# A hybrid GDN/attention/S5 layer on eight cores: a new written order of the mixing steps

## The chip, the cores and the metric

One Trainium2 chip, all eight cores, one launch. Every core computes 64 of the 512 tokens of the output; no core talks to another. The metric is the device time in microseconds of the slowest core.

## The reference

One layer of a hybrid trunk in float32, 512 tokens of width 1024:

```python
h = rmsnorm(x, norm1_g)
proj = h @ w_in                                   # 1024 x 2408, split into 13 parts
o_a = gated_deltanet(a_q, a_k, a_v, a_z, a_a, a_b, ...)   # GDN: 4 heads of 64, chunks of 64
o_b = moba_attention(m_q, m_k, m_v)               # 4 heads of 64
o_c = mla_attention(c_q, c_kv, c_kr, ..., cos, sin)  # 4 heads, a rotated key shared by the heads
o_d = s5_ssm(s_u, ...)                            # 16 groups, complex linear scan, GLU
x = x + concatenate([o_a, o_b, o_c, o_d]) @ w_out
h = rmsnorm(x, norm2_g)
gate, val = split(causal_dwconv(h @ ffn_w_up, ffn_conv_w), 2)   # 1024 -> 2 x 2816
x = x + (silu(gate) * val) @ ffn_w_down
out = rmsnorm(x, final_norm_g)
```

In GDN every chunk needs a triangular inverse; the state then goes from chunk to chunk. In S5 the inputs are rotated, scanned with real decays, and rotated back.

## The kernel before

Each core holds a frame of the 512 tokens that end with its own 64 and computes on it what its own tokens need; queries, outputs and the FFN are on 66 tokens (64 and a halo of 2).

**The order of work is a list.** `ORDER` holds (step, argument) pairs. Every engine walks through the whole list and does its own share of each step, waiting on semaphores; nothing is reordered when the kernel runs. The steps that matter here:

- `proj`/`evac` of a tile: products of the frame with a part of w_in, and the copy out of PSUM. Tiles take two PSUM banks in turn, so each waits for the copy of the tile two places before. `uA`, `uB`, `su` feed S5; `mk0`, `mk1`, `zm` MoBA (and GDN's gate); `cq`, `css`, `kvss`, `cqn`, `mlaq`, `mlak0/1`, `mlavA/B` MLA; `bt`, `lt0..3` are transposes for S5.
- GDN, for two pairs p of heads: `gkk, gkq, gv`, then the block inverse in six levels (`m1`, `m2`; from level 1 on `m1` begins with transposes that ScalarE copies back), `yt`, `guw`, `gpt`, seven state products `rec.p.c` (each needs VectorE's update of the state before), and `gws, gfin, gout, gfac, gouT`. VectorE ends a pair in line 1570, which writes `mix[:, p]` and raises `late_dve[p]` to `MIXED`.
- S5: `z` (block states), `horner` (GpSimd), `bu` (inputs, VectorE rotates them, GpSimd adds), `scan` (VectorE: two scans, line 1602, and four products, line 1605; GpSimd adds), `y`, `gelu`, `glu`.
- Attention, for eight heads u (0 to 3 MoBA, 4 to 7 MLA): `score`, `diag` (softmax factor), `pt` (transposed weights), `pv`; after every second head ScalarE writes `mix[:, 2 + u // 2]`.
- `out k`: the product of one row block of w_out with `mix`, summed in PSUM over all eight.

In the version before, `ORDER` is made by functions: the two GDN pairs side by side as the main line (`chain`, `side_by_side`), and the list `FILL` plus the attention steps spread over it by the shares in `PACE` (`woven`). S5's `scan` is one step. The shared key of MLA is rotated by VectorE at the end of `evac mlaq` into a scratch tile and head 0's rows of `k96` (lines 1460 to 1462), and GpSimd copies it to heads 1 to 3.

**Weights** come in units of 128 x 4096 floats on SyncE's queue, in order: six of w_in, two of w_out (`U_OUT0`), then 17 of the FFN (`up` and `down` in turns). Each unit has a slot, and the queue stops at the first unit whose slot is still in use. The first eight go round a ring of three slots. FFN units take nine slots in a written order: S5's tables, S5's buffer, a ring slot, three slots in GDN's buffers, the frame, and two ring slots:

```python
FFN_SLOTS = [S_S5, S_S5BUF, U_LATE % RING, S_GDN, S_GDN + 1, S_GDN + 2, S_FRAME, U_OUT0 % RING,
             (U_OUT0 + 1) % RING]
...
first = {S_FRAME: [(pv_done, 2 * H)], S_S5: [(y_ps, 1)], S_S5BUF: [(y_ps, 1)]}
first.update({S_GDN + n: [(late_dve[p], MIXED) for p in range(PAIRS)] for n in range(3)})
```

So the first two FFN units wait for S5's `y`, the third for `mlavB` and `glu`, the next three for both GDN pairs, then one for the last `pv` and two for `out` steps. From the tenth on, a unit waits until the FFN has used the unit that lies in its slot. In the FFN TensorE does 11 `up` groups (products with 66 tokens) and 6 `down` parts (512 wide), in the order of the units.

Of the kernel before, what the change touches and what calls it, by code (L numbers as in the profile page):

```python
# [23 lines left out]
RING = 3  # L24
# [10 lines left out]
H = 4  # L35
# [26 lines left out]
MIX_ORDER = [6, 7, 2, 3, 4, 5, 0, 1]  # L62
# [4 lines left out]
FILL = ["bt", "lt0", "lt1", "lt2", "lt3", "uA", "uB", "z 0", "mk0", "z 1", "mk1", "su", "cq", "horner 0", "bu 0",  # L67
        "css", "zm", "bu 1", "kvss", "cqn 0", "scan 0", "mlaq", "mlak0", "mlak1", "y 0", "gelu 0",
        "mlavA", "mlavB", "glu 0", "glu 1", "score 0", "score 1", "diag 0", "score 2", "diag 1"]
LEAD = 0  # L70
PACE = (0.0, 0.114, 0.339, 0.424, 0.552, 0.625, 0.714, 0.803, 1.0)
# [154 lines left out]
def hybrid_core(nc, a):  # L226

    ctx = ExitStack()
    with ctx:
# [3 lines left out]
        def sem(name):  # L233
            return ctx.enter_context(nc.semaphore(name))
# [126 lines left out]
        gain = rstd  # L361
        y_sb = gkv[:].rearrange("p j t -> p (j t)")[:, JF * OWN:JF * OWN + L]
# [5 lines left out]
        FFN_SLOTS = [S_S5, S_S5BUF, U_LATE % RING, S_GDN, S_GDN + 1, S_GDN + 2, S_FRAME, U_OUT0 % RING,  # L368
# [4 lines left out]
        def bank(b, n=L, at=0):  # L373
# [44 lines left out]
         magz_ready) = (sem(n) for n in (  # L418
# [3 lines left out]
            "glu_gate", "s5_mixed", "scan_decay"))  # L422
# [75 lines left out]
        def steps(plan):  # L498

            out = []  # L500
            for name in plan:
                out += [(name.split()[0], int(name.split()[1]))] if " " in name else tile(name)
            return out

        def chain(p):
            levels = [(s, (p, l)) for l in range(1, LEVELS) for s in ("m1", "m2")]
            return ([("gkk", p), ("gkq", p), ("gv", p), ("m1", (p, 0))] + levels + [("yt", p), ("guw", p), ("gpt", p)]
                    + [("rec", (p, c)) for c in range(NCH - 1)] + [("gws", p), ("gfin", p), ("gout", p), ("gfac", p), ("gouT", p)])

        def woven(main, fill):  # L510

            out, n = [], 0
            for m, step in enumerate(main):
                out.append(step)
                part, rest = divmod((m + 1) / len(main) * (len(PACE) - 1), 1)
                part = int(part)
                share = PACE[part] + rest * (PACE[min(part + 1, len(PACE) - 1)] - PACE[part])
                upto = round(len(fill) * share)
                out += fill[n:upto]
                n = upto  # L520
            return out

        def side_by_side(first, second):
            out = []
            for m in range(max(len(first), len(second))):
                out += first[m:m + 1] + second[m:m + 1]
            return out

# [6 lines left out]
        c0, c1 = chain(0), chain(1)  # L535
        ORDER += [c0[0]] + tile("ckv")[5:] + [("silu", "k1"), ("silu", "v1")] + tile("mvA")[:3] + [c0[1]]
        ORDER += tile("mvA")[3:] + [c0[2], ("s5pow", 0), ("gnorm", 1)] + tile("mvB")[:3] + [c0[3]] + tile("mvB")[3:5]
        ORDER += [("gates", 1)] + tile("mvB")[5:]
        fill = steps(FILL)
        for u in range(2 * H):  # L540
            fill += [("pt", u)]
            if u:
                fill += [("pv", u - 1)]
            if u == 1:
                fill += [("out", MIX_ORDER.index(6)), ("out", MIX_ORDER.index(7))]
            if u > 1 and u % 2:
                fill += [("out", MIX_ORDER.index(2 + u // 2 - 1))]
            if u + 3 < 2 * H:
                fill += [("score", u + 3)]
            if u + 2 < 2 * H:  # L550
                fill += [("diag", u + 2)]
# [1274 lines left out]
```

## Time and profile before

| | |
|---|---|
| median of 3 runs | 341.06 us (337.29 to 345.22) |
| profiled execution, time | 339.2 us |
| its span, slowest core (6) | 337.4 us |
| spans of the eight cores | 328.8 to 337.4 us |
| TensorE busy | 293.2 us (87%) |
| VectorE, ScalarE, GpSimd busy | 140.3, 111.7, 56.5 us |
| read from HBM by one core | 56.03 MB |

The rows below are of core 6 unless a row's group says otherwise; times count from the start of its span. A matmul in float32 shows as two instructions, and the ends of neighbouring matmuls overlap, so the time from start to start tells what one costs. An idle time stands in square brackets with the engine that ended it; "issue" names no engine, and a wait for a DMA can stand so.

### The profile page before, as it was taken

To read this page: it belongs to the slowest core of one execution; us is meant where nothing else is said; L and a number is where in the kernel's file an instruction comes from. 1 tells how busy PE (TensorE), PEld (TensorE's weight loads), DVE (VectorE), ACT (ScalarE), POOL (GpSimd) and SP (SyncE) were. 2 spreads that over 40 slices of the span, in tenths; PEclk is the share of its full clock that TensorE was granted. 3 is DMA by queue.
4 is the path that set the end of the run, shared out by engine and by line. 5 is a ranking of instruction groups with operands and counts; after the bars stand their busy time and mean duration, and the time that the engine had idled before them with its cause. 6 is when DMAs were issued, how large, how long until landed. Compare 5 with 4: busy or idle time off the path is not lost.

```text
span 337.4 us, 8972 instructions; the slowest of 8 cores (328.8 to 337.4 us)
## 1 busy us (share of the span) xinstructions
PE 293.2 (87%) x3988; PEld 212.9 (63%) x3988; DVE 140.3 (42%) x354; ACT 111.7 (33%) x243; POOL 56.5 (17%) x120
## 2 busy tenths in 40 slices
PE   5899999989989999999999299999895577969693
PEld 2344644667778865768996274776885557747470
DVE  1788659613542126532316914434223322334231
ACT  2524943843420301223436328324131201121113
POOL 9310293197010000000705320000000000000000
PEclk9599999999979999999999969599997979999799
DMA  6999352250000015001607007950699999999931
GB/s 118 324 347 317 131 193 57 68 183 2 0 2 2 2 68 183 2 2 33 219 2 253 0 0 229 323 231 3 223 313 327 334 319 328 355 355 340 355 163 31
DMA packets 6405, 56.85 MB, mean 168 GB/s; under 512 B 864, under 2 KB 864, under 8 KB 2912
## 3 DMA queue, kind: packets, MB, share of 16 engines
q1 hardware_dynamic: 6368, 56.30, 51.0%
q8 instruction: 31, 0.51, 0.6%
q14 instruction: 6, 0.05, 0.1%
HBM read 56.03 MB, written 0.26 MB: 167 GB/s over the span
## 4 chain that ended last, share of the span: by engine, by line
PE 75%; DVE 8%; issue 7%; ACT 5%; DMA 2%; POOL 1%; SPq 0%; DVEq 0%; ACTq 0%; POOLq 0%
PE ps L643 71%; PE ps L748 3%; DMA hT<-frame 2%; DVE q L1457 1%; DVE arena L1508 1%; DVE arena L1605 1%; DVE arena L1602 1%; ACT L1056 1%; DVE magz L1661 0%; PE ps L714 0%; DVE gkv L1340 0%; DVE arena L1595 0%; DVE arena L1503 0%; POOL arena L1780 0%; POOL arena L1786 0%
## 5 line engine op out<-in xcount | busy, mean ns | idle before, releaser
L643 PE MATMUL ps<-hT,ring 128*64 128x66 f32 (+2 forms) x432 | 74.2, 350 | 3.1 <-DMA ring<-weights 2.2
L643 PEld LDWEIGHTS ps<-hT,ring 128*64 128x64 f32 (+1 forms) x432 | 35.6, 154 | 32.8 <-issue 25.6
L643 PEld LDWEIGHTS ps<-arena 128*64 128x64 f32 (+1 forms) x828 | 35.2, 146 | 18.2 <-issue 11.0
L643 PE MATMUL ps<-arena 128*64 128x64 f32 (+1 forms) x828 | 40.3, 235 | 6.6 <-DVE gkv L1547 6.6
L643 PE MATMUL ps<-ring,hT 128*128 128x256 f32 x128 | 30.4, 386 | 0.0
L1310 ACT ACTIVATE magz<-const,vec 128x64 f32<-128x64 f32 x44 | 11.7, 336 | 49.2 <-DVE const L1655 49.2
L1528 DVE TENSOR_TENSOR arena<-ps,const 128x512 f32<-128x512 f32 x12 | 8.3, 692 | 44.5 <-PE ps L643 44.5
L643 PEld LDWEIGHTS ps<-ring,hT 128*128 128x128 f32 x128 | 23.6, 190 | 5.0 <-issue 1.7
L643 PE MATMUL ps<-mok,arena 128*64 128x66 f32 x640 | 21.5, 226 | 5.7 <-issue 5.6
L1063 ACT ACTIVATE arena<-ps 64x512 f32<-64x512 f32 x24 | 14.1, 589 | 34.6 <-PE ps L748 34.3
L643 PEld LDWEIGHTS ps<-mok,arena 128*64 128x64 f32 x640 | 21.0, 141 | 6.8 <-issue 6.5
L1655 DVE TENSOR_TENSOR const<-ps,gate 128x264 f32<-128x264 f32 x11 | 4.8, 432 | 47.3 <-PE ps L643 40.6
L1661 DVE SCALAR_TENSOR_TENSOR magz<-const,vec,magz 128x64 f32<-128x64 f32 x88 | 18.2, 280 | 13.3 <-ACT magz L1310 13.3
L643 PE MATMUL ps<-mok,ring 128*64 128x66 f32 x384 | 13.8, 237 | 4.1 <-issue 4.1
L643 PEld LDWEIGHTS ps<-mok,ring 128*64 128x64 f32 x384 | 13.7, 152 | 5.2 <-issue 5.2
L748 PE MATMUL ps<-const,arena 128*64 128x128 f32 x96 | 13.4, 286 | 0.9 <-DVE arena L1537 0.6
L748 PEld LDWEIGHTS ps<-const,arena 128*64 128x64 f32 x96 | 10.7, 116 | 4.1 <-issue 2.7
L643 PE MATMUL ps<-arena,gkv 128*64 128x512 f32 x48 | 13.2, 683 | 0.0
L1757 POOL MEMSET arena<- 128x528 f32 x1 | 0.5, 537 | 63.6 <-ACT su L1140 63.6
L1537 DVE TENSOR_TENSOR arena<-arena,ps 128x512 f32<-128x512 f32 x10 | 6.9, 686 | 9.9 <-PE ps L643 9.9
L1277 ACT ACTIVATE hT<-ps,smx 66x512 f32<-66x512 f32 x8 | 5.5, 683 | 15.6 <-DVE smx L1628 15.6
L1627 DVE TENSOR_REDUCE smx<-ps 66x1 f32<-66x512 f32 x8 | 5.5, 686 | 12.1 <-PE ps L643 12.1
(292 smaller groups left out, 440.6 us busy)
## 6 DMA issues: line engine op xcount, KB each, us to landing
ring<-weights SPq DMA_DIRECT2D x11, 2048.0 KB, 21.0
arena<-weights SPq DMA_DIRECT2D x8, 2048.0 KB, 28.3
hT<-weights SPq DMA_DIRECT2D x2, 2048.0 KB, 32.1
hT<-frame SPq DMA_DIRECT2D x8, 256.0 KB, 8.2
ring<-weights SPq DMA_DIRECT2D x4, 512.0 KB, 9.8
rot<-weights SPq DMA_DIRECT2D x2, 1024.0 KB, 22.9
s5w<-weights SPq DMA_DIRECT2D x2, 1024.0 KB, 26.0
const<-constants SPq DMA_DIRECT2D x1, 1610.0 KB, 15.0
```

The lines of the kernel that those rows point to most:

```text
L643: return pe.matmul(out, lhsT, rhs, start=start, stop=stop)
L748: ins = pe.transpose(YT[:, c, :], s["X"][:, c], ident)
L1056: act.preload_act_table_set("natural_log_exp_and_others")
L1063: act.activation(half(blocks_of[p]["Y"], e)[:, :, e, :], YT[:, :, CH * e:CH * e + CH], ACT.Copy).then_inc(invT_ready[p], 1)
L1277: act.activation(prob[u % PROBS], bank(6 + u % 2)[0:WIN], ACT.Exp, bias=smx[:, 1, u:u + 1], scale=SCALE[m], accum_out=smx[:, 2, u:u + 1]). ...
L1310: act.activation(conv[g % 2][:, m], up_sb[g % 2][:, m, HALO:WIN], ACT.Copy, scale=V("taps", 2 * 2 * JF + tile_of(g, m))).then_inc(up_tap, 1)
L1457: ins = dve.tensor_tensor(q96[HD:MLA_QK, h], r1[32 * h:32 * h + 32], r2[32 * h:32 * h + 32], ALU.add)
L1528: dve.tensor_tensor(s["M1"], ps3(4 + p), mask, ALU.mult).then_inc(m1_ready[p], 1)
L1537: dve.tensor_tensor(s["X"], s["X"], ps3(4 + p), ALU.subtract).then_inc(x_ready[p], 1)
L1627: link(dve.reduce_max(smx[:, 0, u:u + 1], bank(6 + u % 2)[0:WIN], axis=AX.X))
L1655: dve.tensor_tensor(up_sb[g % 2], up, rstd_row.unsqueeze(1).broadcast_to([P, 4, WIN]), ALU.mult).then_inc(up_scaled, 1)
L1661: dve.scalar_tensor_tensor(t, up_sb[g % 2][:, m, tap:tap + OWN], V("taps", 2 * JF * tap + m // 2 * JF + 2 * g + m % 2), t, ALU.mult, ALU.a ...
```

## The change

The computation is the same. The order of the steps is written out by hand as a text (`WEAVE`) that `planned` reads: `name:n` gives the next n parts of a tile, the dotted words are the other steps with their arguments.

- GDN's steps and S5's come ahead of all attention steps; the S5 chain starts earlier (`su` ahead of `mk0`, `bu` ahead of `yt`), while `mk1` and `zm` come later.
- `scan` becomes three steps: `scan.0` the two scans, `scan.1` and `scan.2` two products each, which GpSimd adds pair by pair. Other VectorE work stands between them.
- The shared key is rotated in a step of its own (`krope`) long ahead of MLA, in place in `misc`, with scratch in `mix`; a step `kcopy` has GpSimd copy it to all four heads.
- The row blocks of w_out are stored in another order (`MIX_ORDER`: GDN, S5, attention), so the first w_out unit holds GDN and S5. The window's load waits for `mlaq`.
- Of the FFN's slots, the first of GDN's waits for pair 0 alone, and the first ring slot of w_out comes ahead of the frame. Unit 3's slot is now given free by `mk1`.

```diff
-MIX_ORDER = [6, 7, 2, 3, 4, 5, 0, 1]
-FILL = ["bt", "lt0", "lt1", "lt2", "lt3", "uA", "uB", "z 0", "mk0", "z 1", "mk1", "su", "cq", "horner 0", "bu 0",
-        "css", "zm", "bu 1", "kvss", "cqn 0", "scan 0", "mlaq", "mlak0", "mlak1", "y 0", "gelu 0",
-        "mlavA", "mlavB", "glu 0", "glu 1", "score 0", "score 1", "diag 0", "score 2", "diag 1"]
-LEAD = 0
-PACE = (0.0, 0.114, 0.339, 0.424, 0.552, 0.625, 0.714, 0.803, 1.0)
+MIX_ORDER = [0, 1, 6, 7, 2, 3, 4, 5]
+WEAVE = """
+m1.0.1 bt gkk.1 lt0 m2.0.1 lt1 uA:4 gkq.1 uA m1.0.2 lt2 gv.1 lt3 krope.0 uB:2 m2.0.2 uB:2 m1.1.0 uB:2
+m1.0.3 uB:2 m1.1.1 z.0 su m2.0.3 m2.1.1 z.1 mk0:2 m1.0.4 horner.0 m1.1.2 mk0:2 m2.0.4 mk0:1 m2.1.2 mk0:2
+m1.0.5 mk0:1 m1.1.3 cq m2.0.5 css m2.1.3 bu.0 yt.0 kvss m1.1.4 bu.1 zm:1 guw.0 zm:1 m2.1.4 zm:1 gpt.0 zm m1.1.5 scan.0 rec.0.0 mk1:2
+m2.1.5 scan.1 rec.0.1 mk1:1 yt.1 scan.2 mk1:1 rec.0.2 mk1:1 cqn.0 guw.1 rec.0.3 mk1:1 rec.0.4 mk1:2 rec.0.5 mlaq gpt.1 y.0 rec.0.6 gelu.0 mlak0 rec.1.0
+mlak1 rec.1.1 kcopy.0 glu.0 glu.1 mlavA gws.0 rec.1.2 mlavB gfin.0 rec.1.3 gout.0 score.0 rec.1.4 gfac.0
+score.1 rec.1.5 gouT.0 score.2 diag.0 rec.1.6 out.2 gws.1 out.3 gfin.1 gout.1 gfac.1
+pt.0 diag.1 score.3 out.0 pt.1 pv.0 gouT.1 diag.2 score.4 out.1 pt.2 pv.1 diag.3 score.5
+pt.3 pv.2 diag.4 score.6 out.4 pt.4 pv.3 diag.5 score.7 out.5
+pt.5 pv.4 diag.6 pt.6 pv.5 diag.7 pt.7 pv.6 out.6 pv.7 out.7
+"""
...
+        swapped = mix[0:32].rearrange("p k t -> p (k t)")[:, 0:L]
...
-        FFN_SLOTS = [S_S5, S_S5BUF, U_LATE % RING, S_GDN, S_GDN + 1, S_GDN + 2, S_FRAME, U_OUT0 % RING,
+        FFN_SLOTS = [S_S5, S_S5BUF, U_LATE % RING, S_GDN, S_GDN + 1, S_GDN + 2, U_OUT0 % RING, S_FRAME,
                      (U_OUT0 + 1) % RING]
...
+        def planned(text):
+
+            steps, parts = [], {}
+            for word in text.split():
+                name, _, n = word.partition(":")
+                step, *args = name.split(".")
+                if args:
+                    args = tuple(int(x) for x in args)
+                    steps.append((step, args[0] if len(args) == 1 else args))
+                    continue
+                first, whole = parts.get(name, 0), PARTS.get(name, 1)
+                parts[name] = min(first + int(n or whole), whole)
+                steps += [("proj", (name, i)) for i in range(first, parts[name])]
+                if parts[name] == whole:
+                    steps.append(("evac", name))
+            return steps
...
-        UNIT_FREE = {0: [done("k1")], 1: [done("ckv")], 2: [done("uB")], 3: [done("su")], 4: [done("zm")],
+        UNIT_FREE = {0: [done("k1")], 1: [done("ckv")], 2: [done("uB")], 3: [done("mk1")], 4: [done("zm")],
                      5: [done("mlavB"), (glu_ps, 2)]}
...
-            first.update({S_GDN + n: [(late_dve[p], MIXED) for p in range(PAIRS)] for n in range(3)})
+            first.update({S_GDN + n: [(late_dve[p], MIXED) for p in range(1 if n == 0 else PAIRS)] for n in range(3)})
...
-                    sp.wait_ge(krot, 1)
+                    sp.wait_ge(*used("mlaq"))
                     sp.dma_start(x2T.rearrange("p k t -> p (k t)"), a["window"]).then_inc(s_win, 16)
...
-                        pe.wait_ge(krot, 1)
-                        pe.wait_ge(kcopy, H - 1)
+                        pe.wait_ge(kcopy, H)
...
-                        dve.wait_ge(*used(name))
-                        dve.tensor_tensor(ropet[0:32, 0], misc[0:32], C("ropec", hi=32), ALU.mult)
-                        link(dve.tensor_tensor(ropet[0:32, 1], misc[32:64], C("ropes", lo=32, hi=64), ALU.mult))
-                        dve.tensor_tensor(k96[HD:MLA_QK, 0], ropet[0:32, 0], ropet[0:32, 1], ALU.add).then_inc(krot, 1)
+                elif step == "krope":
+
+                    dve.tensor_tensor(swapped, misc[32:64], C("ropes", lo=32, hi=64), ALU.mult)
+                    link(dve.tensor_tensor(misc[0:32], misc[0:32], C("ropec", hi=32), ALU.mult))
+                    dve.tensor_tensor(misc[0:32], misc[0:32], swapped, ALU.add).then_inc(krot, 1)
...
-                    for r in range(2):
-                        ins = dve.tensor_tensor_scan(rotated[:, r], mz, rotated[:, r], 0.0, ALU.mult, ALU.add)
-                    link(ins)
-                    for m, (r, t) in enumerate(((0, rotc), (1, rots), (0, rots), (1, rotc))):
-                        ins = dve.tensor_tensor(prod[:, m], rot4[:, r], t[:, :, 0:WIN], ALU.mult)
-                    ins.then_inc(unrot, 1)
+                    if arg == 0:
+                        dve.wait_ge(rot_sum, 1)
+                        dve.wait_ge(magz_ready, 1)
+                        mz = magz[:].rearrange("p s t -> p (s t)")
+                        for r in range(2):
+                            dve.tensor_tensor_scan(rotated[:, r], mz, rotated[:, r], 0.0, ALU.mult,
+                                                   ALU.add).then_inc(scanned, 1)
+                    else:
+                        dve.wait_ge(scanned, 2)
+                        both = ((0, 0, rotc), (1, 1, rots)) if arg == 1 else ((2, 0, rots), (3, 1, rotc))
+                        for m, r, t in both:
+                            dve.tensor_tensor(prod[:, m], rot4[:, r], t[:, :, 0:WIN], ALU.mult).then_inc(unrot, 1)
...
-                    pool.wait_ge(unrot, 1)
-                    pool.tensor_tensor(prod[:, 0], prod[:, 0], prod[:, 1], ALU.add).then_inc(xs_ready, 1)
-                    pool.tensor_tensor(prod[:, 2], prod[:, 2], prod[:, 3], ALU.subtract).then_inc(xs_ready, 1)
-                elif step == "evac" and arg == "mlaq":
-
-                    pool.wait_ge(xs_ready, 2)
+                    if arg:
+                        pool.wait_ge(unrot, 2 * arg)
+                        m, op = ((0, ALU.add), (2, ALU.subtract))[arg - 1]
+                        pool.tensor_tensor(prod[:, m], prod[:, m], prod[:, m + 1], op).then_inc(xs_ready, 1)
+                        pool.wait_ge(xs_ready, arg)
+                elif step == "kcopy":
+
                     pool.wait_ge(krot, 1)
-                    for h in range(1, H):
-                        copy(k96[HD:MLA_QK, h], k96[HD:MLA_QK, 0]).then_inc(kcopy, 1)
-                        pool.wait_ge(kcopy, h)
+                    pool.wait_ge(*done("mlaq"))
+                    for h in range(H):
+                        copy(k96[HD:MLA_QK, h], misc[0:32]).then_inc(kcopy, 1)
+                        pool.wait_ge(kcopy, h + 1)
```

## Rows read from the trace of the kernel before

**Rows 1.** The page's part 2, DMA share in tenths, 40 slices of 8.4 us.
```profile
DMA  6999352250000015001607007950699999999931
```

**Rows 2.** Windows: engines' busy time (instructions), TensorE's clock, DMA share, GB/s.
```profile
201.00:226.00 25.00, 24.53 (x313) 15.74 (x303) 10.42 (x38) 12.96 (x29) 0.00 (x0) 0.80 0.80 264
226.00:237.00 11.00, 10.18 (x215) 7.96 (x213) 4.81 (x19) 4.93 (x16) 0.00 (x0) 1.00 0.01 4
...
237.00:326.00 89.00, 68.84 (x1643) 60.14 (x1639) 25.28 (x105) 16.46 (x55) 0.00 (x0) 0.94 0.95 324
```

**Rows 3.** Waits of TensorE: for whom, us in total, times, longest.
```profile
PE ps L643 <- issue: 19.7, 7, 4.1
```

**Rows 4.** SyncE's queue in order of time: start, us, issues.
```profile
157.30 19.34 SPq L627 DMA_DIRECT2D ring<-weights  x2
...
201.67 0.44 SPq L627 DMA_DIRECT2D rot<-weights  x1
...
236.96 1.28 SPq L627 DMA_DIRECT2D arena<-weights  x3
...
291.29 0.33 SPq L627 DMA_DIRECT2D ring<-weights  x1
```

**Rows 5.** Waits of SyncE's queue, longest ones.
```profile
SPq L616 <- DVE mix L1570: 31.4, 1, 31.4
```

**Rows 6.** Line 1570's instructions: ns each, first and last start.
```profile
L1570 DVE SCALAR_TENSOR_TENSOR mix<-ps,vec,gz x2: 284/286/288, 224.2 to 236.6; 128x66 f32<-128x66 f32 x2
```

**Rows 7.** Timeline of TensorE and VectorE: start, us, work, [idle before <-releaser].
```profile
94.16 0.68 PE L643 MATMUL ps<-gq,arena 128*64 128x64 f32 x8 [2.20 <-DVE arena L1508]
...
123.38 2.02 PE L643 MATMUL ps<-utok,arena 128*128 128x128 f32 x16 [0.84 <-issue]
...
189.07 2.88 DVE L1457 TENSOR_TENSOR q<-utok 32x66 f32<-32x66 f32 x4
...
191.99 0.68 DVE L1460 TENSOR_TENSOR utok<-misc,const 32x512 f32<-32x512 f32 x1
...
194.46 0.48 PE L643 MATMUL ps<-arena 128*64 128x64 f32 x4 [6.57 <-DVE gkv L1547]
```

**Rows 8.** Timeline: mk0, guw.0, gpt.0, bu.1, mlaq, scan, guw.1, y.
```profile
127.28 3.70 PE L643 MATMUL ps<-hT,ring 128*128 128x512 f32 x8
...
162.52 3.08 PE L643 MATMUL ps<-arena 128*64 128x64 f32 x47
...
168.97 2.27 PE L643 MATMUL ps<-arena 128*128 128x128 f32 x18
...
176.32 1.16 PE L643 MATMUL ps<-arena,s5w 128*128 128x264 f32 x4
...
181.20 2.19 PE L643 MATMUL ps<-cq,ring 128*64 128x66 f32 x32
...
183.77 2.41 DVE L1602 TENSOR_TENSOR_SCAN arena<-magz,arena 128x528 f32<-128x528 f32 x2 [2.07 <-POOL arena L1790]
184.76 3.13 PE L643 MATMUL ps<-arena 128*64 128x64 f32 x48
...
200.53 0.70 PE L643 MATMUL ps<-arena,s5w 128*32 128x66 f32 x32
```

**Rows 9.** DMA issues by line: count, KB each, median us to landing.
```profile
ring<-weights SPq DMA_DIRECT2D x1, 1024.0 KB, 34.8
...
utok<-window SPq DMA_DIRECT2D x1, 264.0 KB, 4.7
rstd<-gain SPq DMA_DIRECT2D x2, 128.0 KB, 38.9
```

**Rows 10.** Timeline of VectorE: the residual's sum, behind the last out product.
```profile
240.80 0.82 DVE L1642 TENSOR_TENSOR utok<-utok,ps 128x264 f32<-128x264 f32 x2 [3.91 <-PE ps L643]
```

**Rows 11.** Windows of the FFN's second half: cores 5 and 6, in this order.
```profile
285.00:325.00 40.00, 35.27 (x686) 28.76 (x684) 10.73 (x45) 5.84 (x22) 0.00 (x0) 0.78 0.88 297
...
285.00:325.00 40.00, 31.24 (x692) 25.32 (x693) 12.03 (x51) 6.87 (x25) 0.00 (x0) 0.96 0.97 346
```

More of the change, by code:

```diff
@@ L417, in hybrid_core @@
          bu_ps, rot_prod, rot_sum, apart_ready, unrot, xs_ready, y_ps, yd_ready, gelu_ready, glu_ps, glu_sig, s5mix,
-         magz_ready) = (sem(n) for n in (
+         magz_ready, scanned) = (sem(n) for n in (
             "s5_by_scalar", "s5_by_vector", "decay_powers", "rotations", "powers", "b_blocks", "c_blocks",
@@ L421, in hybrid_core @@
             "rotated_sums", "inputs_apart", "unrotated_products", "states_ready", "y_ps", "y_plus_d", "gelu", "glu_ps",
-            "glu_gate", "s5_mixed", "scan_decay"))
+            "glu_gate", "s5_mixed", "scan_decay", "states_scanned"))
         (cq_fac, kv_fac, cq_ready, kv_ready, q_copied, krot, kcopy) = (
@@ L496, in tile @@
             return [("proj", (name, i)) for i in range(PARTS.get(name, 1))] + [("evac", name)]
[L498 to L527, printed above, removed]
+        def planned(text):
[13 more added lines that the diff above has]
+            return steps
         ORDER = [("rms", 0)] + tile("misc")[:8] + [("s5coef", 0), ("rmssum", 0), ("evac", "misc"), ("norm", 0), ("rows", 0)]
@@ L534, in hybrid_core @@
         ORDER += [("gates", 0), ("evac", "qss"), ("s5mag", 0)] + tile("ckv")[:5]
-        c0, c1 = chain(0), chain(1)
-        ORDER += [c0[0]] + tile("ckv")[5:] + [("silu", "k1"), ("silu", "v1")] + tile("mvA")[:3] + [c0[1]]
-        ORDER += tile("mvA")[3:] + [c0[2], ("s5pow", 0), ("gnorm", 1)] + tile("mvB")[:3] + [c0[3]] + tile("mvB")[3:5]
+        ORDER += [("gkk", 0)] + tile("ckv")[5:] + [("silu", "k1"), ("silu", "v1")] + tile("mvA")[:3] + [("gkq", 0)]
+        ORDER += tile("mvA")[3:] + [("gv", 0), ("s5pow", 0), ("gnorm", 1)] + tile("mvB")[:3] + [("m1", (0, 0))] + tile("mvB")[3:5]
         ORDER += [("gates", 1)] + tile("mvB")[5:]
[L539 to L551, printed above, removed]
-        fill += [("pv", 2 * H - 1)]
-        ORDER += woven(c0[4:4 + LEAD] + side_by_side(c0[4 + LEAD:], c1), fill)
-        ORDER += [("out", MIX_ORDER.index(k)) for k in (0, 5, 1)]
+        ORDER += planned(WEAVE)
         OUTS = [arg for step, arg in ORDER if step == "out"]
@@ L1597, in _ @@
                 elif step == "scan":
-                    dve.wait_ge(rot_sum, 1)
-                    dve.wait_ge(magz_ready, 1)
-                    mz = magz[:].rearrange("p s t -> p (s t)")
-                    for r in range(2):
-                        ins = dve.tensor_tensor_scan(rotated[:, r], mz, rotated[:, r], 0.0, ALU.mult, ALU.add)
-                    link(ins)
-                    for m, (r, t) in enumerate(((0, rotc), (1, rots), (0, rots), (1, rotc))):
-                        ins = dve.tensor_tensor(prod[:, m], rot4[:, r], t[:, :, 0:WIN], ALU.mult)
-                    ins.then_inc(unrot, 1)
+                    if arg == 0:
[10 more added lines that the diff above has]
+                            dve.tensor_tensor(prod[:, m], rot4[:, r], t[:, :, 0:WIN], ALU.mult).then_inc(unrot, 1)
                 elif step == "y":
```

## The prediction

> **What bounds the kernel now.** I read the page's DMA line first, then the windows of the last third, then the queue. The DMA line shows a core that moves almost nothing for long stretches while TensorE is busy, and that moves at the top of its scale from slice 30 to slice 38 of 40 [rows 1]. The windows give that end a price: from 226 to 237 us the DMA share is 0.01 (4 GB/s) with TensorE busy 10.2 of 11.0 us, and from 237 to 326 it is 0.95 (324 GB/s) with TensorE busy only 68.8 of 89.0 [rows 2]. So the last 89 us are the FFN waiting for its weights. TensorE's waits say the same: seven waits with no engine as releaser, 19.7 us in all, the longest 4.1 [rows 3]: one is a 0.84 of the mixing (below), the other six stand in the FFN, ahead of a unit's first product.
>
> What sets the time is therefore when the stream of FFN weights starts and whether it runs through. The queue shows it: the first FFN unit goes out at 201.67 us, two more right behind it, the fourth only at 236.96 [rows 4]. The queue's own waits name who held it for 31.4 us: the vector instruction L1570 that writes `mix` of a GDN pair [rows 5]. It runs twice, first for pair 0 at 224.2 us, then for pair 1 at 236.6 [rows 6], and unit 3's slot waits for both. The attention steps that stand between GDN's steps in the written order are what makes pair 1 that late.
>
> In the mixing stage itself TensorE is bound by its own stream of steps, with three stalls that the change touches: 2.20 us for `gkq` of pair 1, 0.84 us ahead of `z`, and 6.57 us ahead of a state product, because VectorE was doing the rotation of q (2.88 us) and of the shared key (three times 0.68) ahead of the state's update [rows 7].
>
> **The change, part by part** (times of core 6, from its profiled execution of 337.4 us span, 339.2 us time).
>
> *S5 ahead.* `bu.1` runs from 176.32 to 177.48 [rows 8]. In the new order these steps stand behind it: guw.0 to rec.0.0, which now fill 162.5 to 176.3 (13.8) except for bu.0, of the form of bu.1 (1.16), and the small css (0.4, estimate), so 12.3 us; and the eight parts of mk1, of the form of mk0's (four took 3.70, their ends overlapping by 0.1), so 7.1. kvss, two products of that form, comes ahead of it (1.0). The `uA` product fills the 2.20 wait for `gkq`, and other tiles the 0.84. Added are three short waits, where two block transposes now stand closer than ScalarE's copies of the first: 0.6, an estimate. bu.1 then ends at 177.5 - 12.3 - 7.1 + 1.0 - 3.0 + 0.6 = 156.7.
>
> *The scan in three steps.* It adds no work: two scans (2.41 [rows 8]) and four products. VectorE now does rec's and m2's short instructions between them. I take one wait from it: rec.0.1 comes 2.8 us of TensorE work after m1.1.5, while VectorE needs 3.5 for mask, scan and first state, so 0.7. The scan's inputs come from GpSimd, which today releases it 6.3 us after bu.1's end (183.77 against 177.48); VectorE now reaches it some 13 us after (12.3 of TensorE's steps and a mask), so GpSimd is hidden by 7 us; beyond them each us would count once.
>
> *The shared key early, in place.* Its three VectorE instructions (2.0 us) move into a stretch where TensorE has uB's products in front of it: nothing on the path. The copies for the heads go to GpSimd (four in place of three) far ahead of score 4; nothing else is queued behind them there. With it goes the largest part of the 6.57 us stall and what follows it at the lower clock. If the cover failed, its price is 2 us once.
>
> *The weight queue.* This is the part that decides. Unit 3's slot is now used last by mk1 and not by su, so the first of the two w_out units leaves later than its 157.30 [rows 4], and everything behind it in the queue waits too. mk1 ends 27.2 us after bu.1: 12.3 (the steps above) + 7.1 (mk1) + 3.1 (guw.1 [rows 8]) + 4 (m2.1.5, yt.1 and four state products, estimate from guw.1's 48 instructions in 3.13) + 0.7. So the queue starts at 156.7 + 27.2 = 183.9. From there it has no reason to stop. Behind w_out's two units (13 us at 324 GB/s) the stream is at 197 when it wants the S5 slots; The window's load, now behind mlaq's use by VectorE (some 4 us of copies and rotation after its products), goes at 190; y ends at 183.9 + mlaq 2.2, gpt.1 2.3 (as gpt.0), y 0.7, a state product 0.3 = 189.4 [rows 8], before 201. The ring slot needs `mlavB`, about 8 us later, and is wanted at 210. GDN's first slot needs pair 0 alone and the next two pair 1: they are wanted at 216.5 and 223. Even if the steps from y to pair 1's L1570 took as long as they do now (200.53 to 236.6 with the attention steps among them [rows 6, 8]), that is 224.8, 2 us late once; without those that moved behind I count some 22 us, so 211. All later slots are freed by the FFN itself or by `out` steps near 228.
>
> Bytes from 183.9 on: 18 units of 2.097 MB (128 rows of 4096 floats), a last one of 1.05, the window 0.27 and the gain 0.26 [rows 9]: 39.3 MB. At 324 GB/s [rows 2] they take 121.4 us and land at 305.3. Today the last load is issued at 291.29 and lands 34.8 us later, at 326.1 [rows 4, 9]; the span ends 11.3 us after that. So the new span is 305.3 + 11.3 = 316.6 and, with the 1.8 us around it, **318 us**. Against the profiled 339.2 this is a gain of 21. The median of the runs (341.06) lies 1.9 above the profiled one; I keep 318 and let the range hold that.
>
> *What is late next?* Mixing's end moves from 240.8 [rows 10] to about 228 (the stalls of rows 7, the lower clock of 201 to 226, 0.80 [rows 2], and some 4 us of new waits against them). From there FFN's products need 61 us at full clock (68.84 busy at a mean of 0.94, less 3.7 of mixing): 229 + 61 = 290, well ahead of the last weights. The other order of the slots costs nothing and asks for the frame's slot, free only after the last pv, one place later, behind the ring slot that `out.1` frees.
>
> The clock speaks against the gain: from 285 to 325 core 5 was granted 0.78 and core 6, on the same die, 0.96 [rows 11]. The Trainium skill (TensorE: Matmul & The Clock Gate, Part 1) says that a die on which several cores run dense matmuls is taken, as a whole, to 13/16 of the clock; by that rule all cores would stand where core 5 does, and the trace bears it out for some of them only.
>
> **Rivals.**
>
> 1. *The clock.* A denser late mixing and FFN are granted less. At core 5's 0.78 [rows 11] FFN's 61 us become 78, and the last 45 us of mixing 13 more: 242 + 78 + 6 for the end = 326, time 328. For: core 5's lower clock comes just where weights stream and TensorE is busy 88%. Against: without the fall into mixing it is 229 + 78 + 6 = 313, still behind the weights.
>
> 2. *The stream is slower beside mixing.* From 201 to 226 it ran at 264 GB/s with a share of 0.80 [rows 2]. With that rate for the first 45 us (11.9 MB) and 324 for the rest (27.4 MB, 84.6): 183.9 + 129.6 + 11.3 + 1.8 = 327. Against: that window holds the stream's start and end.
>
> 3. *Faster than forecast.* Core 6 with its DMA share at full from 285 on ran at 346 GB/s [rows 11]; then 113.6 us and 311 in all; without the 1.3 us of waits that I added, and with TensorE's lag behind the last load at 8 (an estimate: it then only waits for loads), 306. The Trainium skill (DMA: Bandwidth & Descriptors, Specifications) gives about 358 GB/s of HBM per core; by it the sum would be 306.
>
> 4. *The release does not come earlier.* Pair 1 still ends at 236.6 because ScalarE's table loads and the softmax instructions in its fixed order stand ahead of GDN's last steps. Then four units go out before (pair 0's slot asks for pair 0 alone) and 26.5 MB from 237 on: 237 + 81.8 + 11.3 + 1.8 = 332, at the edge of what can be told from no change.
>
> 5. *Slower.* S5's chain now stands ahead of all attention and ahead of w_out's load. VectorE waits in order at scan.0, and behind it stand both GDN pairs' states and block products, behind those mk1, and behind mk1 the whole queue. If GpSimd's `rot_sum` comes X us after VectorE has reached the scan, the end moves by X: no gain at 21, over 2% slower from 28 on (346). For: today VectorE already waits 2.07 us for GpSimd at the scan [rows 8]. Against: the 7 us by which GpSimd is hidden there now, so that it would have to come 28 + 7 late.
>
> **How the numbers follow.** Forecast 0.62; rival 1 0.12; rival 2 0.11; rival 3 0.08; rival 4 0.04; rival 5 0.03. The likeliest gives 318. The range takes in rivals 1 to 3: 305 to 330. Two per cent, 6.8 us, is about what a measurement of this kernel can tell from no change; faster by more (below 334) is 0.92 with half of rival 4 and a little of the others' upper ends taken off, within it 0.05, slower 0.03.
>
> **What would show it.** In the new profile: DMA share without a gap from about 184 to 305 us, two w_out loads at its start; y's products near 189 in place of 200.5; L1570 at about 202 and 211; no 6.6 us stall under VectorE's rope; mixing's end near 228; FFN's first ten units without a wait and waits of 2 to 3 us only in the last five. Wrong would be: a gap in the stream (rival 4 or 5), a stream under 300 GB/s (2), or TensorE busy to the end with the weights landed 15 us before (1).

## The result, and the profile after

The changed kernel takes **329.52 us** (median of 4 runs, 328.00 to 330.66), the kernel before 341.14 beside it; the ratio is 0.969, 95% interval 0.960 to 0.979. Ratios leave out runs in the chip's slower state (here one of 345.22 of the kernel before); by the runs behind the ratio the gain is 10.4 us. The prediction was 318, a gain of 21. The time is inside the range, by 0.5 us; the size of the gain is not what the working gave.

Nearly every step came as told. The page's DMA line, which answers to [rows 1], has no gap from the w_out loads to the end of the stream; above it stands TensorE's granted clock:
```profile
PEclk9599999999999999999999997899999698888886
DMA  6899415060000051000000499999999999999001
```
SyncE's queue (core 5, start, us, issues; against [rows 4]) and the longest wait for a GDN pair in it, against the 31.4 us of [rows 5]:
```profile
182.40 0.80 SPq L603 DMA_DIRECT2D ring<-weights  x2
...
188.24 0.45 SPq L603 DMA_DIRECT2D rot<-weights  x1
...
201.33 11.98 SPq L603 DMA_DIRECT2D arena<-weights  x3
...
282.30 0.33 SPq L603 DMA_DIRECT2D hT<-weights  x1
```
```profile
SPq L592 <- DVE mix L1546: 10.7, 1, 10.7
```
The stream starts at 182.4 (told: 183.9) and its last load lands at 305.9 (told: 305.3; 302.7 is the median of the eight cores). The two pairs' `mix` (then L1570, now L1546) come at 201.0 and 212.0 (told: 202 and 211), y's products at 186.9 (189), the residual's sum behind the last out product at 229.1 (228, from 240.8 in [rows 10]). The 6.57 us stall of [rows 7] is gone.

The FFN is not. Windows of core 5 (busy time, instructions, clock, DMA share, GB/s), against [rows 2]:
```profile
195.00:226.00 31.00, 29.86 (x481) 20.33 (x482) 12.90 (x45) 11.52 (x35) 0.00 (x0) 0.89 0.99 330
226.00:237.00 11.00, 8.27 (x224) 7.78 (x219) 1.51 (x4) 1.26 (x3) 0.00 (x0) 1.00 0.99 335
237.00:326.00 89.00, 69.68 (x1397) 57.10 (x1396) 26.95 (x111) 19.41 (x63) 0.00 (x0) 0.85 0.74 252
```
From 237 on TensorE is busy 69.7 of 89.0 us, as it was (68.8), though the weights come 20 us earlier. Its waits without a releaser, against the 19.7 us in [rows 3]:
```profile
PE ps L619 <- issue: 16.0, 9, 4.1
```
Medians over the eight cores of each profiled execution (FFN: from its first up product to the start of TensorE's last instruction; waits: those of TensorE over 0.4 us in it; clock: lengths of the stretches below full clock that begin in it, each times the missing share):

| kernel | last weights land | FFN starts | FFN takes | waits in it | lost to clock |
|---|---|---|---|---|---|
| before | 322.5 | 235.9 | 91.0 | 16.0 | 13.0 |
| changed | 302.7 | 228.7 | 90.8 | 17.6 | 9.6 |

The weights are 19.8 us earlier, the FFN starts 7.2 earlier, and it takes as long as before. The lag from the last load's landing to the end, 11.3 us in the prediction (8.7 to 13.9 on the cores of the kernel before), has become 20 to 24.

### The profile page after: what moved, and what is told of

Its sections match the earlier page's. It is cut to its first block, busy times and chain, and to the rows that moved or that the text cites. A ratio compares the mean times of both kernels' runs of the same rounds, so it can differ in the third digit from the quotient of the medians.

```text
span 327.0 us, 8973 instructions; the slowest of 8 cores (321.5 to 327.0 us)
## 1 busy us (share of the span) xinstructions
PE 293.4 (90%) x3988; PEld 212.9 (65%) x3988; DVE 143.9 (44%) x354; ACT 112.2 (34%) x243; POOL 57.4 (18%) x121
## 4 chain that ended last, share of the span: by engine, by line
PE 81%; ACT 6%; issue 6%; DVE 4%; DMA 1%; SPq 0%; ACTq 0%; DVEq 0%
PE ps L619 78%; PE ps L724 3%; DVE hT L1353 1%; DMA hT<-frame 1%; ACT arena L1038 1%; ACT L1031 1%; PE ps L690 1%; DVE gkv L1315 0%; DVE smx L1606 0%; ACT hT L1252 0%; ACT L1237 0%; ACT L1233 0%; ACT L1117 0%; ACT hT L1141 0%; ACT arena L1221 0%
## 5 line engine op out<-in xcount | busy, mean ns | idle before, releaser
L619 PEld LDWEIGHTS ps<-arena 128*64 128x64 f32 (+1 forms) x828 | 32.9, 142 | 11.1 <-issue 8.2
L619 PE MATMUL ps<-arena 128*64 128x64 f32 (+1 forms) x828 | 37.8, 230 | 0.3 <-ACT arena L1038 0.3
L619 PE MATMUL ps<-mok,arena 128*64 128x66 f32 x640 | 24.8, 244 | 5.6 <-issue 5.6
L619 PEld LDWEIGHTS ps<-mok,arena 128*64 128x64 f32 x640 | 24.2, 159 | 6.9 <-issue 6.5
L619 PE MATMUL ps<-mok,ring 128*64 128x66 f32 x512 | 17.9, 233 | 6.8 <-issue 6.8
L619 PEld LDWEIGHTS ps<-mok,ring 128*64 128x64 f32 x512 | 17.5, 148 | 8.2 <-issue 8.2
L724 PE MATMUL ps<-const,arena 128*64 128x128 f32 x96 | 12.4, 272 | 0.8 <-ACT arena L1038 0.8
L619 PEld LDWEIGHTS ps<-mix,ring 128*64 128x64 f32 x256 | 9.9, 160 | 2.6 <-issue 2.1
L619 PE MATMUL ps<-mix,ring 128*64 128x66 f32 x256 | 10.9, 248 | 0.3 <-ACT mix L1264 0.3
L1353 DVE TENSOR_SCALAR hT<-hT,n 128x512 f32<-128x512 f32 x8 | 7.8, 991 | 6.0 <-ACT arena L1051 6.0
```

The source lines that it names most:

```text
L619: return pe.matmul(out, lhsT, rhs, start=start, stop=stop)
L724: ins = pe.transpose(YT[:, c, :], s["X"][:, c], ident)
L1353: dve.tensor_scalar(frame(k), frame(k), n1[:, k:k + 1], None, ALU.mult).then_inc(gained, 1)
```

## The experiments

**Where the waits lie.** The timeline of TensorE in the changed FFN (start, us, work, [idle before <-releaser]):
```profile
242.81 0.40 PE L619 MATMUL ps<-mok,ring 128*64 128x66 f32 x6
245.96 3.79 PE L619 MATMUL ps<-mok,ring 128*64 128x66 f32 x121 [2.75 <-issue]
...
249.59 0.33 PE L619 MATMUL ps<-mok,arena 128*64 128x66 f32 x4
253.50 6.25 PE L619 MATMUL ps<-mok,arena 128*64 128x66 f32 x122 [3.58 <-issue]
```
These waits stand after six and after four products of a unit, not ahead of the first, so its weights were there. Counting what ran up to five of the waits (windows from 0; instructions of TensorE and of its weight loads in brackets), first the kernel before (core 6), then the changed one (core 5):
```profile
0.00:254.00 254.00, 233.20 (x2734) 164.39 (x2734) 116.20 (x254) 95.88 (x190) 56.54 (x120) 0.95 0.41 128
0.00:263.00 263.00, 238.76 (x2861) 169.81 (x2862) 118.58 (x264) 97.14 (x194) 56.54 (x120) 0.94 0.43 135
0.00:270.00 270.00, 242.82 (x2989) 173.74 (x2990) 121.21 (x276) 99.38 (x202) 56.54 (x120) 0.94 0.44 140
0.00:285.50 285.50, 255.39 (x3244) 184.45 (x3245) 125.29 (x293) 101.07 (x208) 56.54 (x120) 0.94 0.47 150
0.00:299.00 299.00, 266.01 (x3499) 193.09 (x3499) 130.06 (x313) 103.81 (x218) 56.54 (x120) 0.94 0.50 160
```
```profile
0.00:244.00 244.00, 229.09 (x2734) 160.77 (x2734) 119.75 (x254) 96.52 (x190) 57.37 (x121) 0.97 0.45 150
0.00:251.00 251.00, 233.05 (x2861) 164.60 (x2862) 122.13 (x264) 98.12 (x196) 57.37 (x121) 0.97 0.46 156
0.00:260.30 260.30, 239.58 (x2989) 170.99 (x2990) 124.51 (x274) 98.80 (x198) 57.37 (x121) 0.96 0.48 162
0.00:274.00 274.00, 250.78 (x3244) 180.69 (x3245) 128.84 (x293) 101.54 (x208) 57.37 (x121) 0.96 0.51 170
0.00:290.00 290.00, 263.27 (x3499) 190.75 (x3499) 133.60 (x313) 104.29 (x218) 57.37 (x121) 0.96 0.53 180
```
Both kernels wait at the same instructions, some 255 recorded ones (products and weight loads) apart or twice that. It is so on all sixteen cores of the two: every wait of over 0.4 us in the FFN for which the profile names no releaser stands after 2479, 2606, 2734, 2861, 2989, 3117, 3244, 3371, 3499 or 3753 products of TensorE. The page's DMA queues say what comes in such portions:
```profile
q1 hardware_dynamic: 6368, 56.30, 50.7%
q8 instruction: 31, 0.51, 0.6%
```
31 packets of 16 KB for 3988 + 3988 recorded instructions: some 256 for each packet, or 64 bytes an instruction. In the DMA records of core 5 such a packet ends 1.33, 1.35, 1.35, 1.54, 1.32, 1.51, 1.41 and 0.93 us ahead of the ends of the eight waits from 231 to 291 us. **New theory: in the FFN TensorE waits for its own instructions**, which come slowly beside the weight stream. Rivals: the step on record (weights), the chain of VectorE and ScalarE that frees the up units' banks, and the clock.

**1. The stream later, the packets smaller, half of the loads.**
```
late_stream:  sp.wait_ge(out_done, 2)                # ahead of the first FFN unit's issue
split4:       4 x dma_start(piece[:, c:c + 1024])    # in place of one dma_start per unit
half_loads:   if u < U_FFN0 + len(FFN_SLOTS): dma_start(...)
```


> The changed kernel, with the first FFN unit (and the window ahead of it) issued only after the second output product, at about 206 us instead of 188 us, so that the weight stream pauses for about 8 us and everything behind it lands some 7 to 8 us later (last landing about 312 us instead of 304 us). Theory on record: FFN runs at the stream's heels, so the time rises by 7 to 8 us, to 336 to 338 us. Theory of instruction fetch: every unit of the changed kernel lands at least 11 us before its first product, so nothing waits for it: 328 to 332 us.

> The changed kernel, with every weight unit loaded in four DMAs of a quarter of its columns: the weight packets shrink from 16 KB (8 KB in the two-part slot) to 4 KB, the bytes and their order stay. Theory of instruction fetch: in the trace of the changed kernel each wait of TensorE inside the FFN falls at a multiple of 256 of its instructions (5213, 5469, 5723, 5979, 6235, 6489, 6999, 7507 recorded on core 5), which is 16 KB, the size of the 31 packets of queue q8 (instruction), and ends about 1.4 us after such a packet has come; so TensorE waits for its own instructions, which stand behind weight packets. Behind packets of a quarter the size they come sooner: the waits inside the FFN shrink from some 16 us to under 6 us, and the time becomes 314 to 322 us. Theory on record (FFN waits for its weights): the same bytes at the same rate land at the same time, 327 to 331 us. If smaller packets move the weights slower, the last landing comes after 306 us and the time is 333 us or more under both.

> The kernel before, with the same four DMAs per weight unit. Theory of instruction fetch: its waits inside the FFN shrink as well, but its stream starts at 201.7 us and its last weights land at 326 us, so that it can gain only what its last units do not need: 335 to 341 us. Then the change is worth 15 to 22 us instead of 10.5. Theory on record: 340 to 343 us, no change.

> The changed kernel without the loads of the eight FFN units that take a slot for the second time; those units compute with the weights that lie there, so the output is not the reference's. No weight is in flight after about 253 us. Theory of instruction fetch: the waits of TensorE after 255 us (some 8 us on core 5, and the stretches of lower clock behind them) go, while those before 253 us stay: 312 to 321 us. Theory of the chain through VectorE and ScalarE (the up units wait for the release of their bank): the waits stay, since nothing of that chain changes: 327 to 331 us. For the lower granted clock of 0.81 at the end: if it needs DMA and TensorE together, it goes; if TensorE alone, it stays.

Kernel before beside them: 341.47. *Late stream*: 331.84 (ratio 0.967, 0.960 to 0.974; the changed kernel had 0.969). The last weights land 13.1 us later (315.8, median; 7 to 8 were expected) and the FFN takes 3.0 us longer. An FFN at the stream's heels would have moved by all of it: the step on record falls. *Split*: 329.89 and, for the kernel before, 344.69. The packets did shrink, and the waits did not:
```profile
DMA packets 16486, 56.87 MB, mean 174 GB/s; under 512 B 1984, under 2 KB 1984, under 8 KB 16320
```
```profile
PE ps L624 <- issue: 17.0, 9, 3.6
```
The FFN's waits come to 16.4 us (median). So the instructions don't wait for single long packets; that part of the theory falls. The kernel before gained nothing either (ratio 1.009, 1.004 to 1.014; told 335 to 341). In the changed kernel the last weights landed 8.7 us later (311.4, median), for which the expectation had put the time at 333 or more; that it took 329.89 speaks once more against the step on record. *Half of the loads*: 314.36. While the stream runs (to 256 us, median) the waits stand at the old places, the longest on core 6 after 2734 products (4.12 us). Behind 260.2 us no core has one of over 0.4 us without a releaser, and TensorE takes 818 + 816 instructions in 34 us, 5.3 us for 256 with the down units among them:
```profile
256.00:290.00 34.00, 33.24 (x818) 29.47 (x816) 13.83 (x59) 7.17 (x26) 0.00 (x0) 1.00 0.05 13
```
The FFN takes 76.1 us, 14.7 less. No core falls to 0.81 here, so the clock might be the cause as well as the instructions; but the unedited changed kernel, run on another chip in section 5, has no core at 0.81 either, loses 6.0 us to the clock in place of 9.6 (medians), and its FFN takes 90.1 us, so it isn't the clock. The chain of VectorE and ScalarE is unchanged here, so it isn't the cause. That the units had their weights early was so in the changed kernel too; what is new is the quiet DMA.

**2. Fewer instructions, the same stream.** An up unit's four output blocks are each computed in strips of 64 columns. In the wide kernels some blocks take their 128 columns at once, with half the instructions:
```
- ins = strips(bank(4 + g % 2, WIN, WIN * m), ...)
+ ins = (mm if m % 2 else strips)(...)               # wide_half; wide_all: mm
+ ins = (mm if m == 1 else strips)(...)              # wide_quarter; wide_eighth: and g % 2
```


> The changed kernel, with two of the four output blocks of every FFN up unit computed by weights 128 columns wide instead of by two strips of 64: an up unit is then 192 instructions of TensorE instead of 256, with the same products. Theory of instruction fetch: under the weight stream TensorE gets 256 instructions per some 7.2 us (packets of queue q8 at 236.98, 243.70, 250.88, 258.23, 265.84 and 274.16 us on core 5 of the changed kernel) and runs them in some 4.7 us; 192 of them come in 5.4 us. A block of 128 columns costs 1.2 us in strips; in one piece some 1.6 us, if only the moving of 66 columns counts (385 ns for 256 columns), up to 4 us if each load of 128 columns (190 ns) stands beside nothing. At the low price FFN's waits fall from 16 us to under 6 us and the time to 316 to 323 us, although TensorE works longer; the stream's end (304 us plus 11 us) stops it there. Theory of the chain through VectorE and ScalarE: nothing gained, 331 us or more.

> The same with all four blocks of an up unit 128 columns wide: 128 instructions a unit. Theory of instruction fetch: 128 instructions come in 3.6 us, less than a unit takes, so no wait of over 0.5 us at a multiple of 256 instructions is left in the FFN; the time is then what the wide blocks cost: at 1.6 us each 320 to 328 us, above 330 us at a higher price. If the waits stay as they are (16 us in the FFN), the theory falls.

> The kernel before with the same two wide blocks of four. Theory of instruction fetch: its waits shrink as well, but now its weights, the last of which land at 326 us, stop it: 333 to 339 us, so that the change would be worth 15 to 20 us on top of wide blocks, as the prediction had it, instead of 10.5 us. Theory that the change gives only the earlier end of mixing: the difference of the two wide kernels is 10 to 12 us, as without wide blocks.

Kernel before: 341.48. The changed kernel with two wide blocks 351.89, with four 370.04 (one run), the kernel before with two 340.50. The ratios are 1.030 (1.018 to 1.042) with two and, for the kernel before, 0.996 (0.990 to 1.003). The waits at multiples of 256 are gone from the FFN (one of 1.1 to 2.3 us at its start is left on seven cores with two wide blocks, none with four). None of the expected times came: on those seven cores of the changed kernel the clock fell to half at the FFN's start and stayed there for 41 to 51 us (with four wide blocks on four cores, for 61). A core at half clock also needs its instructions more slowly, so the proof rests on the cores at full clock. Windows of core 2 and of core 7, which fell for 3.4 us only:
```profile
232.00:280.00 48.00, 45.71 (x382) 43.79 (x377) 7.14 (x30) 5.98 (x18) 0.00 (x0) 0.54 0.87 303
```
```profile
232.00:280.00 48.00, 46.83 (x672) 40.60 (x672) 15.41 (x64) 10.74 (x34) 0.00 (x0) 1.00 1.00 345
```
Core 7 has no wait without a releaser of over 0.4 us in its FFN, beside a stream of 345 GB/s (to 280 us), and neither has any core of the kernel before with two wide blocks, where all eight keep full clock there (core 6):
```profile
243.00:320.00 77.00, 76.66 (x1056) 64.88 (x1056) 23.50 (x100) 15.68 (x54) 0.00 (x0) 1.00 1.00 331
```
A unit took 11.1 us on core 2 and 6.03 on core 7. Even at full clock this FFN takes 89.5 us (core 7; 89.4 in the kernel before with two wide blocks), nearly all of it TensorE's work: a wide block costs 1.93 us against 1.04 in strips (both from the kernel with one wide block, below), not the 1.6 against 1.2 that I had taken.

> The changed kernel with one of the four output blocks of every FFN up unit 128 columns wide: 224 instructions a unit. From the run with two wide blocks: at full clock an up unit of 192 instructions takes 6.03 us, a down unit 3.5 us, with no wait; a unit of 256 in strips takes some 4.8 us, and 256 instructions come in some 7.2 us beside the stream. Two up units and a down unit (64 instructions) then take 2 x 5.4 + 3.5 = 14.3 us of TensorE and 16.2 x 512/576 = 14.4 us of fetching, against 16.2 us of fetching in strips: some 10 us less over the five and a half turns of the FFN. Theory of instruction fetch: waits inside the FFN under 8 us and 317 to 323 us, unless the clock falls at the start of the FFN and stays at half, as it did on seven cores with two wide blocks (then 335 us or more). Theory on record, and that of the chain: 330 to 333 us, no gain.

> The changed kernel with one block of four 128 columns wide in every second up unit: 240 instructions a unit on average. By the same sum 13.6 us of TensorE and 15.3 us of fetching for two up units and a down unit. Theory of instruction fetch: half the gain of one wide block in every unit, 323 to 327 us, waits inside the FFN some 10 us; theory on record: 329 to 331 us.

Kernel before: 343.36. With one block in four wide the changed kernel takes **322.24** (ratio 0.936, 0.928 to 0.944), with one in eight 327.27 (0.949). The waits in the FFN fall from 17.6 us to 3.8 and 9.6 (medians), the FFN takes 83.2 and 87.8. On the page of the first, the clock stays up behind 256 us, on every core:
```profile
PEclk9799999999999999999999999699959799999999
```
```profile
PE ps L619 <- issue: 2.8, 2, 1.5
```

**3. A short queue.** SyncE waits for the last but one of the 512 KB loads before it issues the next (`sp.wait_ge(*landed[-2])`).

> The changed kernel, each weight unit in four DMAs of 512 KB and, from the first FFN unit on, never more than two of them in flight: SyncE waits for the last but one before it issues. 1 MB is then queued instead of 6 to 8 MB, 64 KB for each of 16 DMA engines, 3.2 us at the 330 GB/s that the stream moved. Theory of instruction fetch, queued behind the bytes in flight: the packet of instructions starts less than 3.5 us after the block of 256 is begun (4.7 to 5.7 us in the changed kernel), the waits fall under 6 us, and the time is 316 to 326 us if the stream keeps 310 GB/s. If the fetch is slow for another reason than the depth of the queue, the waits stay and the time is 329 to 334 us. If the stream falls under 290 GB/s, its last landing moves behind 318 us and the time over 332 us.

384.69: the stream fell to 201 GB/s, far under the 290 from which the expectation had put the time over 332, and the FFN waits for each unit's weights. These waits for weights stand in the profile without a releaser too, ahead of a unit's first product, so it is not the missing name that tells the two kinds apart but the place and the landing. This unit's weights landed at 307.36 (core 5):
```profile
307.44 1.15 PE L631 MATMUL ps<-mok,rot 128*64 128x66 f32 x16 [4.70 <-issue]
```
The two waits at the old places shrank to 0.45 and 0.91 us (2.75 and 3.58 in the changed kernel), and packets of instructions came 4.0 to 6.4 us apart from 233 to 248 us. So instructions come faster beside a slower stream, though TensorE also asked for them more slowly there; whether the depth of the queue or its rate matters stays open.

**4. Single parts undone.** `FFN_SLOTS` and the GDN slots' release as before; the scan's three steps in a row.

> The changed kernel with one part undone: the FFN units take their slots in the order of the kernel before, and the first GDN slot waits for both pairs again. Theory of instruction fetch: each unit lands at least 11 us ahead of its use, so a few us of delay of single units change nothing: 328 to 331 us. Theory on record: no more than 2 us slower, since the stream may pause for the later slot: 329 to 333 us.

> The changed kernel with the three steps of the S5 scan written one after the other again, at the place of the last, instead of between the GDN's products. VectorE then holds the GDN's next step for the length of the scan. Theory that the gain is mixing's earlier end (227 us instead of 240.8 us): whatever this adds to the path before the FFN, up to 3 us, comes out at the end one for one: 329 to 333 us. If the S5 output (y) is late by it, the stream starts later too, which by the theory of instruction fetch costs nothing, and by the theory on record as much as it is late.

330.00 (ratio 0.958) and 331.46 (0.962), kernel before 343.36. Neither can be told from the changed kernel. With the scan together the FFN starts 1.2 us later (229.9, median), but so does that of the unedited kernel on another chip (230.0, below): no effect is shown.

**5. Is the early stream worth anything once instructions don't set the pace?**

> The kernel before with one of four blocks of every up unit 128 columns wide, as in the changed kernel of 322.24 us: the instructions no longer set the FFN's pace. Theory on record, now that nothing else holds the FFN: it runs at the heels of its stream, which starts some 20 us later here, so the time is 18 to 22 us above 322.24 us: 340 to 344 us. Theory that the change gives mixing's earlier end alone, whatever the stream does: 9 to 13 us above, 331 to 336 us, since the FFN needs the same 84 us in both.

341.97, but on another chip, with the kernel before at 345.12. A second kernel ran there with it:

> The changed kernel with one wide block in four, and one more product of 128 by 512 (some 0.9 us at full clock, its result read by nobody) ahead of the FFN's first wait, which lasts 1.22 us. If the stretches of half clock that begin at 231 to 233 us on three cores come from that wait, they go, and the slowest core gains 1 to 3 us: 319 to 321.5 us. If they come from the wait for instructions behind it (0.65 to 1.47 us at the second half of the first unit), they stay: 321.5 to 323.5 us.

327.41, which can't be set against the 322.24 of the first chip. So four kernels were run on one chip.

> The changed kernel itself, unedited, beside the three that follow on one chip: 9.5 to 13 us below the kernel before, as measured at first.

> The changed kernel with one wide block in four: 5 to 9 us below the changed kernel on the same chip.

> The kernel before with one wide block in four. If its FFN, no longer held by instructions, runs into its own weights (in its first run a unit's product began 0.04 to 0.05 us after its weights had landed, four times behind 300 us), the wide block gives it little, 0 to 4 us below the kernel before, and the change is worth 15 to 20 us on top of it: the step on record is right once the instructions are out of the way. If the change gives mixing's earlier end alone, the wide block gives the kernel before as much as the changed one, 5 to 9 us, and the difference of the two wide kernels is 9 to 13 us.

> The changed kernel with one wide block in four and the extra product ahead of the FFN's first wait. On the chip of its first run the wait of 1.22 us was gone, but the wait for instructions behind it stayed (0.7 to 1.5 us), and so did half clock after it on most cores: within 1.5 us of the kernel without it. If it keeps the clock up: 1 to 3 us below that.

| on one chip | us | ratio (95%) | last weights | FFN starts | FFN takes |
|---|---|---|---|---|---|
| before | 342.77 | | | | |
| changed | 331.65 | 0.970 (0.964 to 0.977) | 304.3 | 230.0 | 90.1 |
| before, one wide block | 339.42 | 0.990 (0.981 to 0.998) | 322.3 | 236.7 | 90.5 |
| changed, one wide block | 325.99 | 0.955 (0.948 to 0.962) | 305.4 | 230.1 | 84.4 |
| the same and a product ahead | 324.45 | 0.950 (0.944 to 0.955) | 305.6 | 229.8 | 84.2 |

By the runs behind the ratios the change is worth 10.2 us with strips and 11.9 with a wide block: inside the 9 to 13 of the one theory, below the 15 to 20 of the step on record. The wide block gave the kernel before 3.5 us: inside the 0 to 4 of the step on record, below the 5 to 9 of the other. Each ratio has an interval of 2.2 to 2.8 us to either side, so the times alone don't decide. The profile is clearer. The same FFN takes 90.5 us behind the late stream and 84.4 behind the early one, and in the former the profile names the weights for 3.9 to 7.5 us of waits on each core; in the two kernels with strips it did so inside the FFN once, for 0.52 us (kernel before, core 7). Two of these waits of the kernel before with one wide block, whose units landed at 298.53 and 317.09:
```profile
298.57 7.89 PE L643 MATMUL ps<-mok,ring 128*64 128x66 f32 x112 [1.89 <-DMA ring<-weights]
...
317.13 9.15 PE L643 MATMUL ps<-mok,arena 128*64 128x66 f32 x112 [1.96 <-DMA arena<-weights]
```
So some 6 us of the step on record exist, behind a limit that hid them. The extra product cut the FFN's first wait from 1.22 us to 0.16 and gave 1.5 us, which is inside the intervals: not shown.

## Why the prediction was wrong, point by point

- **Start of the stream, no gap, 324 GB/s, last landing at 305**: right, each within 1.5 us on the profiled core. In full windows the stream ran at 330 to 343 GB/s; over all of it, 39.3 MB in 123.5 us, at 318.
- **S5 chain, `mix` of the pairs, end of mixing**: right within 2.5 us. This earlier end is the gain: 7.2 us by the medians of the FFN's start, 9.1 by those of the spans (333.3 and 324.1), 10.2 to 10.4 in the times, which the slowest core makes. Core 6, from which the 240.8 was read, was the last of the kernel before to start its FFN (242.4, median 235.9), so the step from 240.8 to 228 was too large for the other cores.
- **The step that failed: "the last 89 us are the FFN waiting for its weights"**, and with it the lag of 11.3 us carried over behind the last load. I read a busy DMA beside an idle TensorE as cause and effect, and put the six waits "ahead of a unit's first product" without looking. In the kernel before they stand at the same instruction counts as after, in the midst of units whose weights had landed (2 to 16 us ahead of use on core 6; in the changed kernel at least 11.2, core 5). In place of the step the runs showed an FFN of 91.0 and 90.8 us, though the weights came 19.8 us earlier, with 16.0 and 17.6 us of waits for TensorE's own instructions, and a lag of 20 to 24 us. "issue" as a releaser says only that the profile knows none; with the short queue waits for weights stood so too.
- **"FFN's first ten units without a wait"**: wrong by the same step; the first four up units of core 5 hold four waits.
- **61 us of FFN at full clock, so 290 "well ahead of the last weights"**: the work was there, its instructions were not. Beside the stream 256 of them took 6.7 to 8.3 us (packets at 236.98, 243.70, 250.88, 258.23, 265.84 and 274.16 on core 5), while TensorE runs a unit's 256 in 3.75 us when it has them (291.03 to 294.78 in the kernel before).
- **Rival 1, the clock, priced at 328**: its time came within 2 us, its mechanism only in part. Core 5 was granted 0.81 from 285 us on, but what the clock takes from the FFN fell, from 13.0 us to 9.6, so it isn't where the gain went. By the rule of the Trainium skill (TensorE: Matmul & The Clock Gate, Part 1) the die as a whole goes to 13/16. Here cores 0 and 1 did and cores 2 and 3, of the same die, did not: the trace disagrees.
- **Rivals 2 to 5** did not come: the stream ran at 330 GB/s beside mixing (195 to 226 us), pair 1's `mix` was there at 212.0, and VectorE reached the scan without a wait. In rival 3, 358 GB/s put into the same sum gives 307 and not 306 (183.9 + 109.8 + 11.3 + 1.8).
- **Signs of being wrong**: "the weights landed 15 us before" came, "TensorE busy to the end" did not: it waited 17.6 us of its FFN. The list had no sign for an engine that waits for its instructions.
- **Chance of faster 0.92, range 305 to 330**: faster is right, by the earlier end of mixing. That the range held is luck: 329.52 is 0.5 us inside it, its upper end was put there for a slower stream and a lower clock, and on another chip the same kernel took 331.65.

## What to carry to other kernels

Before a wait is put down to a transfer, look where in the unit it stands and when that unit landed, and count the instructions up to it: waits at the same counts in two kernels, in the midst of units that had landed, speak for late instructions and not late data. Where TensorE runs many small instructions beside a full weight stream, price the instructions' own bytes, and trade a few for wider ones up to the point where both limits meet. A limit lifted shows the next: here instructions, then TensorE's work or clock with too many wide blocks, then the weights.

## What the runs showed of the hardware

- Instructions of TensorE come in 16 KB packets for some 256 of them (31 packets for 3988 + 3988 recorded). Beside a stream of 330 to 343 GB/s a packet starts 4.2 to 5.8 us after the wait before it has ended (core 5 of the changed kernel), and 1.0 us when the stream has all but ended (304.89 after 303.87). Four times smaller weight packets change little: 16.4 us of waits in the FFN against 17.6.
- Half clock can hold for 41 to 51 us with TensorE busy 45.7 of 48 us (seven cores of the changed kernel, units of 192 instructions), and for 61 us with units of 128 (four cores). The kernel before with the same units of 192 never fell to it in its FFN; with units of 224 the longest stretch there was 6.8 us. What starts it stays open.
- A clock of 0.81 stands at the end of the FFN on six cores of the changed kernel. It is on no core with half of the loads, but on none of the unedited kernel on another chip either, whose stream ran to 304 us: what brings it stays open.
